# First block of a two-block model on one core: the mLSTM gate rows spread over the partitions by single-pass matmuls on a high and a low part, and the gate slab taken out of PSUM earlier

## The diff under test

- The spreading matmuls of `gate_rows` and the second half of `gate_columns` now read float32r operands. A row vector v is kept as a high part (v rounded to float32r, partitions 0 to 3) and a low part (v minus the high part, partitions 32 to 35) of a 36-partition tile, whose other rows are zero; the weights `pick` and `pick_pairs` hold a one in both places, so one pass sums both parts.
- The bound is clipped before the exponential (on F + M, by `G_LOW` and `G_HIGH`), F + M itself is spread, and ScalarE takes the exponential while it empties the PSUM bank (`spread_exp`). `forget_exp` and `gates_clipped` are gone; `gate_parts` and `bound_parts` are new on VectorE.
- `gates_to_sbuf` and `gates_biased` stand ahead of low parts 8 and 9 in layer 0 (10 was the last ahead of them before) and ahead of low part 10 in layer 1. `to_sbuf(6)` and the convolution steps stand behind `gate_maxima`.
- On TensorE both `gate_rows` follow slab 9, `sums(0)` (the first head norm) stands inside slab 10, after its first three tiles, and `gate_columns` follows slab 10. ScalarE no longer makes high parts 12 and 13 around the gate steps.

```diff
--- before.py
+++ after.py
@@ -13,6 +13,7 @@
 
 
 
+import math
 from contextlib import ExitStack
 
 import concourse.bass as bass
@@ -35,6 +36,7 @@
 EPS = 1e-6
 HD = 64
 BIG = 1e30
+G_LOW, G_HIGH = -0.5 * math.log(1e30), -0.5 * math.log(1e-33)
 
 
 A_PROJ, A_OUT, A_MLP = 23, 8, 64
@@ -245,12 +247,14 @@
         head_eps = sb("head_eps", [P, 1])
         ada_fold = sb("ada_fold", [P, 32])
         ada_rows = sb("ada_rows", [P, 7, 4, 4])
+        pick = sb("pick", [36, 4], F32R)
+        pick_pairs = sb("pick_pairs", [36, 4, HD], F32R)
         few = sb("few", [P, 16])
         mean_eps = sb("mean_eps", [P, 1])
         wgrp = sb("wgrp", [P, LAYERS * 4, P])
 
 
-        sb("before_u2", [P, 148])
+        sb("before_u2", [P, 140])
         with ExitStack() as mlp:
             u2 = sb("u2", [P, MLP_UP, 2, S], F32R, mlp)
             ru = sb("ru", [P, 2, 2 * S], F32, mlp)
@@ -279,6 +283,9 @@
             g_G = sb("g_G", [4, S], F32, mix_a)
             g_E = sb("g_E", [4, S], F32, mix_a)
             ones4 = sb("ones4", [4, S], F32, mix_a)
+            with ExitStack() as until_values:
+                g_M2 = sb("g_M2", [36, S], F32R, until_values)
+                g_G2 = sb("g_G2", [36, S], F32R, until_values)
             vtok = sb("vtok", [P, 3, 4, P], F32, mix_a)
             skswap = sb("skswap", [P, S], F32, mix_a)
             rv = sb("rv", [P, 2, 512], F32, mix_a)
@@ -382,9 +389,9 @@
         qk_e = sem("qk_e"); qk_n = sem("qk_n"); qk_rot = [sem(f"qk_rot{n}") for n in range(2)]; qk_sin = sem("qk_sin"); qk_rope = sem("qk_rope")
         swp_sb = sem("swp_sb")
         cv_first = sem("cv_first"); cv_ready = sem("cv_ready"); cv_silu = sem("cv_silu")
-        f_abs = sem("f_abs"); f_ln = sem("f_ln"); f_M = sem("f_M"); f_G = sem("f_G"); f_E = sem("f_E"); f_E2 = sem("f_E2")
+        f_abs = sem("f_abs"); f_ln = sem("f_ln"); f_M = sem("f_M");
         f_bc = sem("f_bc"); f_bcsb = sem("f_bcsb"); f_uc = sem("f_uc"); f_ucsb = sem("f_ucsb")
-        f_exp = sem("f_exp"); ml_v = sem("ml_v"); ml_rs = sem("ml_rs")
+        f_parts = sem("f_parts"); f_exp = sem("f_exp"); ml_v = sem("ml_v"); ml_rs = sem("ml_rs")
         ml_s = sem("ml_s"); ml_arg = sem("ml_arg"); ml_w = sem("ml_w"); ml_p = sem("ml_p"); ml_nd = sem("ml_nd")
         ml_xo = sem("ml_xo"); ml_h = sem("ml_h"); ml_d = sem("ml_d"); ml_sq = sem("ml_sq"); ml_ss = sem("ml_ss")
         ml_g = sem("ml_g"); ml_yh = sem("ml_yh"); ml_y = sem("ml_y")
@@ -672,10 +679,6 @@
                     act.wait_ge(f_exp, l + 1)
                     nc.scalar.activation(g_a[:], g_E[:], ACT.Ln, bias=1.0).then_inc(f_ln, 1)
 
-                def forget_exp():
-                    act.wait_ge(f_G, l + 1)
-                    nc.scalar.activation(g_E[:], g_G[:], ACT.Exp, scale=-2.0).then_inc(f_E, 1)
-
                 def spread_max():
                     for n in range(2):
                         act.wait_ge(f_bc, l * 2 + n + 1)
@@ -683,7 +686,7 @@
 
                 def spread_exp():
                     act.wait_ge(f_uc, l + 1)
-                    nc.scalar.activation(ebc[:], mx[:, 0], ACT.Copy).then_inc(f_bcsb, 1)
+                    nc.scalar.activation(ebc[:], mx[:, 0], ACT.Exp, scale=-2.0).then_inc(f_bcsb, 1)
 
                 def mask_copies():
                     if l == 0:
@@ -818,17 +821,14 @@
                 conv_first(3)
                 if l == 0:
                     act.dma_start(mask_raw[:], consts[:, N_MASK:N_DEC]).then_inc(s_ln1_mask, 16)
-                ahead(12)
                 forget_log()
-                ahead(13)
-                forget_exp()
                 ahead(14)
                 head_square(0)
                 head_seed(0)
                 ahead(15)
+                spread_exp()
                 conv_silu()
                 spread_max()
-                spread_exp()
                 ahead(16)
                 output_gate()
                 nc.scalar.preload_act_table_set(LOG_EXP)
@@ -1340,6 +1340,10 @@
             def rest_of_vectors():
                 dve.wait_ge(boot_t, 6)
                 boot.done(V.tensor_reduce(ada_fold[:], ident.rearrange("p (a k) -> p k a", a=4), AX, ALU.add))
+                boot.done(V.tensor_copy(pick[0:32], con[0:32, K_ID:K_ID + 4]))
+                boot.done(V.tensor_copy(pick[32:36], con[32:36, K_ID + 32:K_ID + 36]))
+                boot.done(V.tensor_copy(pick_pairs[0:32], con[0:32, K_ID:K_ID + 4].unsqueeze(2).to_broadcast([32, 4, HD])))
+                boot.done(V.tensor_copy(pick_pairs[32:36], con[32:36, K_ID + 32:K_ID + 36].unsqueeze(2).to_broadcast([4, 4, HD])))
                 boot.done(V.tensor_scalar(vecT[:, V_LN2:V_C], acc[:, 3, V_LN2:V_C], float(D) ** 0.5, None, ALU.mult))
                 V.tensor_copy(vecT[:, V_C:P], acc[:, 3, V_C:P]).then_inc(vec_ready, 1)
                 boot.done(V.tensor_copy(vecT[:, P:V_MLN], acc[:, 3, P:V_MLN]))
@@ -1391,12 +1395,18 @@
                     c.link(V.tensor_tensor(g_u[:], gi[:], g_F[:], ALU.subtract))
                     V.tensor_tensor_scan(g_M[:], ones4[:], g_u[:], 0.0, ALU.mult, ALU.max).then_inc(f_M, 1)
                     dve.wait_ge(f_M, l + 1)
-                    V.tensor_tensor(g_G[:], g_F[:], g_M[:], ALU.add).then_inc(f_G, 1)
-                    dve.wait_ge(f_G, l + 1)
-
-                def gates_clipped():
-                    dve.wait_ge(f_E, l + 1)
-                    V.tensor_scalar(g_E[:], g_E[:], 1e30, 1e-33, ALU.min, ALU.max).then_inc(f_E2, 1)
+
+                def gate_parts():
+
+                    c.link(V.tensor_copy(g_M2[0:4], g_M[:]))
+                    V.tensor_tensor(g_M2[32:36], g_M[:], g_M2[0:4].bitcast(F32), ALU.subtract).then_inc(f_parts, 1)
+
+                def bound_parts():
+
+                    c.link(V.tensor_tensor(g_G[:], g_F[:], g_M[:], ALU.add))
+                    c.link(V.tensor_scalar(g_G[:], g_G[:], G_HIGH, G_LOW, ALU.min, ALU.max))
+                    c.link(V.tensor_copy(g_G2[0:4], g_G[:]))
+                    V.tensor_tensor(g_G2[32:36], g_G[:], g_G2[0:4].bitcast(F32), ALU.subtract).then_inc(f_parts, 1)
 
                 def gate_negated():
                     dve.wait_ge(f_uc, l + 1)
@@ -1455,7 +1465,7 @@
                     i = h % 2
                     if h == 0:
                         dve.wait_ge(s_con, 32)
-                    dve.wait_ge(f_bcsb, l * 3 + h // 2 + 1)
+                    dve.wait_ge(f_bcsb, l * 3 + h // 2 + 2)
                     if h >= 2:
                         dve.wait_ge(ml_w, l * 4 + h - 1)
                     V.scalar_tensor_tensor(marg[:, i, 0:S], mbc[:, h], nucol[:, h:h + 1], con[:, K_MT:K_MT + S],
@@ -1480,7 +1490,7 @@
 
                 def ml_bounded():
                     dve.wait_ge(ml_d, l + 1)
-                    dve.wait_ge(f_bcsb, l * 3 + 3)
+                    dve.wait_ge(f_bcsb, l * 3 + 1)
                     c.link(V.tensor_tensor(m_d, m_d, ebc[:], ALU.max))
 
                 def ml_variance():
@@ -1547,6 +1557,8 @@
                     dve.wait_ge(x_ready, 8 * (l * 2 + 1) + 2 * b + 2)
 
                 c.done(V.memset(ones4[:], 1.0))
+                c.done(V.memset(g_M2[:].bitcast(F32), 0.0))
+                c.done(V.memset(g_G2[:].bitcast(F32), 0.0))
                 marks = {}
                 lo_upto(p0 + 2)
                 if l == 0:
@@ -1566,27 +1578,34 @@
                     to_sbuf(2)
                     lo_upto(p0 + 6)
                     to_sbuf(3)
+                    lo_upto(p0 + 7)
+                    gates_to_sbuf()
+                    gates_biased()
+                    lo_upto(p0 + 9)
                 else:
                     lo_upto(p0 + 7)
                     to_sbuf(2, 3)
                     lo_upto(p0 + 9)
+                    gates_to_sbuf()
+                    gates_biased()
+                to_sbuf(5)
                 lo_upto(p0 + 10)
-                gates_to_sbuf()
+                gate_maxima()
                 convolve(1)
-                to_sbuf(5)
-                gates_biased()
+                to_sbuf(6)
+                gate_parts()
                 lo_upto(p0 + 11)
-                to_sbuf(6)
-                gate_maxima()
                 to_sbuf(7)
+                bound_parts()
                 convolve(2)
-                gates_clipped()
                 to_sbuf(8)
+                lo_upto(p0 + 12)
+                convolve(3)
+                to_sbuf(9)
                 lo_upto(p0 + 14)
-                convolve(3)
                 gate_negated()
                 head_norm(0)
-                to_sbuf(9, 10)
+                to_sbuf(10)
                 arguments(0)
                 arguments(1)
                 lo_upto(p0 + 16)
@@ -2245,27 +2264,26 @@
                             pe.wait_ge(ap_ev, e0 + i - 2)
                         slab(p0 + i, hd2, acc[:, i % 3, 0:S],
                              before=(lambda k: pe.wait_ge(h_ready, l * 16 + k + 1)) if i == 0 else
-                             (lambda k: norm_sum(l * 2) if k == (4 if l else 7) else None) if i == 1 else None).then_inc(slab_used, 1)
```

(26 more changed lines are left out.)

## The computation

```python
qk = jax.nn.silu(causal_depthwise_conv(xqk, conv_w, conv_b))
i_pre = (xi + igate_b).astype(jnp.float32).transpose(0, 2, 1)
f_pre = (xf + fgate_b).astype(jnp.float32).transpose(0, 2, 1)
...
log_f = jax.nn.log_sigmoid(f_pre)
...
b = jnp.cumsum(lfc, axis=-1)
d = b[..., :, None] - b[..., None, :] + ic[..., None, :]
d = jnp.where(causal, d, -jnp.inf)
inter = b + m[..., None]
m_t = jnp.maximum(inter, jnp.max(d, axis=-1))
w_intra = jnp.exp(d - m_t[..., None])
...
qk = jnp.einsum('bhtd,bhsd->bhts', qc, kc) * w_intra
...
h = num / jnp.maximum(jnp.abs(den), jnp.exp(-m_t))[..., None]
```

## Baseline

| | |
|---|---|
| time, median of 3 (lowest to highest) | 1400.93 us (1399.66 to 1402.45) |
| the profiled execution: time, span | 1398.38 us, 1396.6 us |
| PE (TensorE) busy | 1376.9 us (99%) |
| PEld (weight loads) busy | 1296.5 us (93%) |
| DVE (VectorE) busy | 1137.2 us (81%) |
| ACT (ScalarE) busy | 850.2 us (61%) |
| TensorE clock granted, mean | 0.997 |
| chain of waits that ended last, share by engine | PE 90%; DVE 5%; ACT 2%; issue 2%; DMA 1% |
| HBM read | 289.43 MB, 208 GB/s over the span |

### One profiled run, no edit

One profiled execution on the slowest core, in us unless ns is written; L12 is line 12 of the kernel. 1 busy time (PEld: TensorE's weight loads), 2 busy tenths in 40 slices (PEclk: granted clock), 3 DMA queues, 4 the chain that ended last, 5 costly groups with the idle time before them and its releaser, 6 DMA issues.

```text
span 1396.6 us, 25742 instructions
## 1 busy us (share of the span) xinstructions
PE 1376.9 (99%) x10381; PEld 1296.5 (93%) x10381; DVE 1137.2 (81%) x1706; ACT 850.2 (61%) x1315; POOL 101.3 (7%) x157
## 2 busy tenths in 40 slices
PE   8999999999999999999999999999999999999998
PEld 7898888899888888899999999998899999999987
DVE  7898998868898998767787789988778877877653
ACT  6776776435876875446577484553565774755452
POOL 2000111000000011003100001111031000000000
PEclk9999999999999999999999999999999999999999
DMA  9643999866446999769945679999599556878662
GB/s 270 160 144 101 287 274 269 254 170 181 136 135 181 292 269 278 221 189 276 286 143 167 188 228 288 308 295 284 168 261 311 153 154 183 237 216 235 184 186 72
DMA packets 472982, 301.34 MB, mean 216 GB/s; under 512 B 15116, under 2 KB 454416, under 8 KB 472736
## 3 DMA queue, kind: packets, MB, share of 16 engines
q1 hardware_dynamic: 455344, 239.57, 61.5%
q0 software_dynamic: 16704, 58.29, 12.7%
q10 hardware_dynamic: 816, 1.84, 0.4%
HBM read 289.43 MB, written 1.05 MB: 208 GB/s over the span
## 4 chain that ended last, share of the span: by engine, by line
PE 90%; DVE 5%; ACT 2%; issue 2%; DMA 1%; SPq 0%; ACTq 0%; DVEq 0%
PE acc L2136 14%; PE acc L2137 14%; PE acc L2138 14%; PE mx L2153 12%; PE mx L2154 7%; PE acc L2153 6%; PE acc L2154 3%; PE mx L2136 2%; PE mx L2137 2%; PE mx L2138 2%; DVE w_lo L1184 1%; PE acc L2181 1%; DMA raw<-in_w_in 1%; PE acc L2183 1%; PE acc L2182 1%
## 5 line engine op out<-in xcount | busy, mean ns | idle before, releaser
L1184 DVE TENSOR_TENSOR w_lo<-raw,w_hi 128x1024 fp32r<-128x1024 f32 x450 | 542.2, 1220 | 106.9 <-ACT w_hi L593 104.6
L593 ACT ACTIVATE w_hi<-raw 128x1024 fp32r<-128x1024 f32 x450 | 466.3, 1053 | 159.3 <-DMA raw<-in_w_in 62.2
L2136 PE MATMUL acc<-h,w_hi 128*128 128x256 f32 (+1 forms) x1472 | 418.7, 284 | 5.7 <-DVE h L1211 3.4
L2137 PE MATMUL acc<-h,w_hi 128*128 128x256 f32 (+1 forms) x1472 | 412.8, 280 | 0.0
L2138 PE MATMUL acc<-h,w_lo 128*128 128x256 f32 (+1 forms) x1472 | 411.6, 280 | 0.0
L2136 PEld LDWEIGHTS acc<-h,w_hi 128*128 128x128 f32 x1472 | 277.3, 188 | 10.9 <-DVE h L1211 3.9
L2137 PEld LDWEIGHTS acc<-h,w_hi 128*128 128x128 f32 x1472 | 277.5, 189 | 1.4 <-issue 1.0
L2138 PEld LDWEIGHTS acc<-h,w_lo 128*128 128x128 f32 x1472 | 277.9, 189 | 0.0
L2153 PE MATMUL mx<-u,w_hi 128*128 128x512 f32 x756 | 263.0, 391 | 0.0
L2154 PE MATMUL mx<-u,w_lo 128*128 128x256 f32 x756 | 213.1, 282 | 0.0
L2153 PEld LDWEIGHTS mx<-u,w_hi 128*128 128x128 f32 x756 | 141.9, 188 | 29.5
(11 more groups left out here) (341 smaller groups left out, 2288.5 us busy)
## 6 DMA issues: line engine op xcount, KB each, us to landing
raw<-in_w_in SPq DMA_DIRECT2D x132, 512.0 KB, 4.3
ada<-in_w_ada POOLq DMA_DIRECT2D x96, 512.0 KB, 5.9
raw<-in_w_ffn_in SPq DMA_DIRECT2D x88, 512.0 KB, 4.5
raw<-in_w_up SPq DMA_DIRECT2D x64, 512.0 KB, 5.6
raw<-in_w_down SPq DMA_DIRECT2D x64, 512.0 KB, 4.7
raw<-in_w_out SPq DMA_DIRECT2D x32, 512.0 KB, 3.9
raw<-in_w_ffn_out SPq DMA_DIRECT2D x32, 512.0 KB, 4.4
raw<-in_w_ret_o SPq DMA_DIRECT2D x16, 512.0 KB, 4.0
```

What stands on the lines that cost most here:

```text
L593: nc.scalar.activation(w_hi[:, n % NS], raw[:, n % NS], ACT.Copy).then_inc(hi_ready, 1)
L1184: V.tensor_tensor(w_lo[:, n % NS], raw[:, n % NS], w_hi[:, n % NS].bitcast(F32), ALU.subtract).then_inc(lo_ready, 1)
L2136: mm(outp, w_hi[:, i % NS, k], rhs[:, k, 0], start=k == 0, stop=False)
L2137: mm(outp, w_hi[:, i % NS, k], rhs[:, k, 1], start=False, stop=False)
```

## On the chip

New time over old: 1.0022, so close to no change.

The changed kernel took 1402.84 us (median of 12, 1401.66 to 1407.18), the kernel before 1399.89 us (median of 12, 1398.68 to 1404.21). The ratio is 1.0022, 95% interval 1.0013 to 1.0031: slower by about 3 us, where 1397.9 us and a gain had been forecast.

A forecast was written before the change was run, and what follows sets the result against it. TensorE was taken to bound the kernel: 4.8 us from the spreads and a 0.8 us wait gave 5.6 us saved, and new waits left about 3 us. Forecast 1397.9 us, range 1395.2 to 1400.6 us.

The forecast's parts named there:

- Time taken out of TensorE's stream counts in full as long as VectorE keeps up: The chain of waits runs through TensorE's projection slabs, so TensorE bounds the kernel there; savings count fully, 5.6 us.
- Spreads, 2.4 us less per layer: In each of two layers, three pairs of float32 spreads on TensorE fall from about 3.1 us to about 0.7 us.
- The 0.8 us wait for the maxima goes: In layer 0 the first spread's 0.8 us wait for the maxima should go, since both spreads now follow slab 9.
- VectorE's added work: 1.5 us for parts, perhaps 1 us for fills and pick tiles: Before bank 8 is emptied, VectorE's added operations take about 1.5 us; layer 0's fills and pick tiles perhaps 1 us.
- 1.5 to 2 us of waiting at the sum in layer 0, none in layer 1: In layer 0 TensorE reaches the sum about 44.5 us, its square ends near 46 us; no new waiting in layer 1.
- 0.5 us per layer where the weighing is late: In each layer, 0.5 us of new waiting where the later mLSTM weighing is late.
- The strongest way to the other side: VectorE's extra layer 0 work delays low parts and bank copies in turn; both layers lose the spreads' gain; about 1402 us.

## Looking back

### Why the prediction was wrong

The main cause of the 3 us: the change starts the sum of the first head norm later, and that sum starts a chain through ScalarE and VectorE, run in program order (seed, high part, copies, three table loads, silu, sigmoid, exponentials, four weighings). TensorE needs the end of this chain for the products of heads 3 and 4. In the kernel before, the chain took 22.37 us from the start of the sum in layer 0 and 21.54 us in layer 1, and TensorE had 22.62 and 22.68 us of its own work between the two ends. So the chain had 0.25 us to spare in layer 0 and 1.1 us in layer 1. In the changed kernel it took about as long (22.44 and 21.35 us), but the sum started 2.43 us later in layer 0 and 0.67 us later in layer 1, counted from the layer's norm sum. The products of layer 0 came 2.3 us later for it; those of layer 1, where the chain had room, 0.6 us sooner.

Two experiments show it. Only the sum was moved from behind slab 9 into slab 10 in the kernel before, with no other part of the change, and it took 1405.0 us, ratio 1.0030 (1.0018 to 1.0041). Between the layer's norm sum and the mLSTM norm's sum its two layers took 3.8 us more. With the sum put back behind slab 9 in the changed kernel and bank 8 copied out earlier, which the sum needs for that, the ratio fell from 1.0022 to 0.9999 (0.9990 to 1.0008).

The sum of layer 0 was late for two reasons. With only bank 8 copied out earlier it came 1.6 us sooner, so that much of the 2.43 us is the late copy on VectorE; the other 0.8 us is its place behind both spreads and three tiles of slab 10, and waits for VectorE ahead of the spreads, which no run tells apart.

Point by point:

- **"Time taken out of TensorE's stream counts in full as long as VectorE keeps up."** This is the step that failed. The profile before shows TensorE 99% busy, and a reader takes that for a path with no other near it; but a second path of nearly the same length ran beside it. In the changed kernel TensorE arrived early and waited: 2.00 us at the second mLSTM scores and 0.36 us at the products of heads 3 and 4 in layer 0, 1.01 and 0.36 us in layer 1. What was taken away or moved from between the sum and those places came back as waits, down to the chain's length. The condition was wrong too: VectorE's load was watched, and not the chain.
- **Spreads, 2.4 us less per layer.** Mis-sized a little. In layer 1, from norm sum to those products, TensorE's time without waits fell from 48.17 us to 47.56 less 1.37, which is 46.19 us: 2.0 us. The prediction took one pair to fall to 0.24 us; in the changed kernel's layer 1 the last slab matmul started at 346.77 us, the four spreads of the rows at 346.97 us, and the second slab matmul behind them at 347.86 us, which is about 0.86 us for two pairs and not 0.48 us. The Trainium skill, "FP8 and Floating Point Precision", section "TensorE Precision Notes", says that true float32 goes through the array in 4 passes; the trace of the kernel before agrees roughly: 1.06 us for two float32 matmuls of 256 columns, 0.53 us each, beside 0.12 us for each single-pass matmul in a stream.
- **The 0.8 us wait for the maxima goes.** It went, but about as much came back ahead of the first spread in layer 0, 0.4 us of it as a wait of slab 9 for a bank that VectorE copied out late: less slab 9 (24 matmuls at 0.117 us, 2.8 us), norm sum to first spread took 22.7 us, and in the kernel before, less its wait, 21.7 us.
- **VectorE's added work: 1.5 us for parts, perhaps 1 us for fills and pick tiles.** Right in kind. The fills took 0.54 us and the four pick copies 1.0 us. The copy of bank 8 started at 45.99 us instead of 42.82 us, and with fills and pick copies on other engines the head sum came 1.3 us sooner in its layer. With the single-pass spreads in the old order of TensorE and VectorE, layer 0 took 2.7 us longer from norm sum to products than in the kernel before, with 1.80 us of waiting at the first spread and 1.12 us at the sum; layer 1 took 1.7 us less.
- **1.5 to 2 us of waiting at the sum in layer 0, none in layer 1.** Right, or nearly: 1.45 us, and none. In part this is luck, as both of its terms came over 1 us late: the square ended at 47.1 us and not near 46 us, and TensorE got to the sum at 45.8 us and not at 44.5 us. And in layer 1 the sum still came 0.67 us later, because it stands behind both spreads and three tiles of slab 10; the prediction put that place at nothing.
- **0.5 us per layer where the weighing is late.** Mis-sized most: 2.36 and 1.37 us. TensorE's waits for the weighings were that long. The prediction had only a late weighing in view; what made it late was the whole chain behind the sum, most of it on ScalarE, and its length can be read off the kernel before: head sum at 44.32 us, fourth weighing over at 66.69 us, TensorE there at 66.94 us.
- **"The strongest way to the other side", about 1402 us, by low parts and bank copies one after another.** Near in time (1402.84 us), and in part right: bank 8 was late in layer 0. But with it copied out early the kernel still took 1401.21 us, and both layers did not lose alike: layer 1 was 0.6 us faster up to the products. With the float32 spreads kept, no work added on VectorE and only the order changed, the kernel took 1403.92 us; this one says less, as it lacks what the spreads give, and its head sums ran at a lower granted clock.

The granted clock is no part of the cause: the profiles of the kernel before and of the changed one have it at 1.00 in every stretch of 2 us from 14 to 400 us.

What stays open: no kernel here was faster than the one before by more than its interval, so it is not shown that the single-pass spreads can be turned into time. With the sum early, the spread of the bound behind slab 10 became the next limit in that chain (ScalarE waited 0.98 us for it in layer 0), and TensorE waited 1.0 us at the fourth head sum of layer 1. The changed kernel waited 0.8 us there too, which is more than the 0.6 us that its layer 1 had gained. All six kernels here with the single-pass spreads have 0.8 to 1.0 us of waiting for squares at the fourth and fifth head sums of layer 1, and all four with the float32 spreads have 0.2 us. So most of what layer 1 gains is taken back further on; no experiment took this wait away. The single-pass spreads in the old order and the new order with the float32 spreads, each by itself, gave ratios of 1.0013 and 1.0022; why they do not add is not shown.

### What to carry to other kernels

A 99% busy engine does not say that its saved time counts: for each operation that is moved, find what it releases on the other engines, follow that to where the busy engine needs its result, and compare the two lengths. Here 22.37 us stood beside 22.62 us, and that was in the trace before. Work that starts such a chain goes early, but not ahead of what the chain needs further on: with the sum behind slab 9 the chain itself waited for a spread and grew by 1.1 us. That savings ahead of the chain's start are worth more than savings between its ends follows from this account; no kernel here shows it as time.

### What the runs showed of the hardware

- **The granted clock.** Several of the rearranged kernels had a stretch at the lower level that neither the kernel before nor the changed one had there. With bank 8 copied out first, after 2.07 us without matmuls, the granted clock fell from full speed to 0.5, the lower of the two levels (1.2 and 2.4 GHz). Each row has the stretch, its length, the busy us (and instructions) of PE, PEld, DVE, ACT and POOL, then the granted clock, the busy share of the DMA engines and GB/s:

```profile
62.00:64.00 2.00, 0.30 (x3) 0.10 (x1) 1.75 (x5) 2.00 (x4) 0.00 (x0) 1.00 1.19 290
64.00:66.00 2.00, 1.63 (x10) 0.98 (x10) 1.97 (x3) 1.10 (x3) 0.00 (x0) 0.92 0.92 225
66.00:68.00 2.00, 2.00 (x10) 0.81 (x10) 1.97 (x4) 1.04 (x2) 0.00 (x0) 0.50 0.00 0
68.00:70.00 2.00, 2.00 (x22) 1.48 (x20) 1.93 (x5) 1.54 (x3) 0.00 (x0) 0.73 0.00 0
```

  TensorE came to the products of heads 3 and 4 1.2 us behind the fourth weighing there. With the fills and pick copies off VectorE a wait of 1.98 us at the same place was followed by the same drop (0.50 from 66 to 68 us). In the changed kernel a wait of 2.00 us at that place left the clock at 1.00 in its profile. With only the order changed the clock stood at 0.50 from 46 to 48 us, behind four float32 spreads with 4 rows of weights and no wait of TensorE, and the head sum took 1.91 instead of 1.02 us; in layer 1 it was the same, 0.50 from 350 to 352 us. The chain behind the sum was 0.9 us longer in layer 0 and 0.8 us in layer 1 in that kernel, and this is part of its 1403.92 us.
- **Table loads.** ScalarE's chain holds three, at 1.28 us each (in layer 0 of the changed kernel at 52.49, 56.88 and 58.82 us). The Trainium skill, "ScalarE: Activation LUTs", section "What ACT_TABLE_LOAD costs", states about 1283 ns for the load and about 1380 ns of drain besides; the load agrees, and no drain shows here: the copy of the bound ended at 52.47 us, the load started at 52.49 us and the next activation at 53.78 us.
- **Small operations.** On VectorE 256 elements on 4 partitions took 0.27 to 0.42 us each, the 0.42 us being also what 256 elements on each of 128 partitions take (the copy of bank 8 at 45.99 us). Splitting a row vector of 4 partitions into two parts took 0.73 us (40.66 to 41.39 us), more than that copy.
